# ScalarE multiplies half of each group's first one-hots by the gates

## The edit

In the first round VectorE multiplies only the first four tokens' one-hots of a group by the gates. ScalarE does the other four in place, one operation for each token, with the token's gate as the scale. Two semaphores are new: `hots_marked` (the first one-hots are written) and `hots_weighed` (ScalarE is done), and TensorE waits for the latter too. ScalarE weighs a group two ahead of the one that it copies. The second round is as before.

```diff
@@ -807,6 +807,7 @@
 
                     n = i * 2 + (l * ROUNDS * GROUPS + s)
                     pe.wait_ge(hots_ready, n + 1)
+                    pe.wait_ge(hots_weighed, i * 2 + (l * GROUPS + s + 1))
                     pe.wait_ge(gates_ready, n + 1)
                     for t in range(GROUP):
                         first = t if t < GROUP // 2 else t - 1
@@ -1137,9 +1138,23 @@
                                              mid[s][:, :].rearrange("p (q r i) -> p q i r", q=SPARE, r=QUAD), ACT.Copy
                                              ).then_inc(gates_ready, 1)
 
-                with act.Fori(0, GROUPS // 2) as i:
+                def weigh_hots(i, s):
+
+                    act.wait_ge(hots_marked, i * 2 + (l * GROUPS + s + 1))
+                    for t in range(GROUP // 2, GROUP):
+                        last = nc.scalar.activation(hot1[:, s, t, :], hot1[:, s, t, :], ACT.Copy,
+                                                    scale=pick_t[:, 2, bass.ds(i * (2 * GROUP) + (s * GROUP + t), 1)])
+                    last.then_inc(hots_weighed, 1)
+
+                act.wait_ge(picks_t_ready, l + 1)
+                for s in range(2):
+                    weigh_hots(0, s)
+                with act.Fori(0, GROUPS // 2 - 1) as i:
                     for s in range(2):
                         take_gates(0, i, s)
+                        weigh_hots(i + 1, s)
+                for s in range(2):
+                    take_gates(0, GROUPS // 2 - 1, s)
                 row_gelu(2 * l, 0)
                 for g in range(ROUNDS):
                     q = 2 * l + g
@@ -1457,25 +1472,38 @@
             def peer(l):
                 dve.wait_ge(picks_t_ready, l + 1)
 
-                def hots(g, i, s):
-
-                    dve.wait_ge(gates_full, i * 2 + ((l * ROUNDS + g) * GROUPS + s + 1))
+                def hots(i, s):
+
+                    dve.wait_ge(gates_full, i * 2 + ((l * ROUNDS + 1) * GROUPS + s + 1))
                     tokens = bass.ds(i * (2 * GROUP) + s * GROUP, GROUP)
                     wide = [P, GROUP, ROUND]
                     full = [P, GROUP, NK]
-                    steps.free(tt_op(hot1[:, s, :, :], iota_keys[:, g * ROUND:(g + 1) * ROUND].unsqueeze(1).to_broadcast(wide),
+                    steps.free(tt_op(hot1[:, s, :, :], iota_keys[:, ROUND:2 * ROUND].unsqueeze(1).to_broadcast(wide),
                                      pick_t[:, 0, tokens].unsqueeze(2).to_broadcast(wide), ALU.is_equal))
                     steps.behind(tt_op(hot2[:, s, :, :], iota_keys[:, :].unsqueeze(1).to_broadcast(full),
                                        pick_t[:, 1, tokens].unsqueeze(2).to_broadcast(full), ALU.is_equal))
                     tt_op(hot1[:, s, :, :], hot1[:, s, :, :], pick_t[:, 2, tokens].unsqueeze(2).to_broadcast(wide), ALU.mult
                           ).then_inc(hots_ready, 1)
 
+                def first_hots(i, s):
+                    dve.wait_ge(gates_full, i * 2 + (l * ROUNDS * GROUPS + s + 1))
+                    tokens = bass.ds(i * (2 * GROUP) + s * GROUP, GROUP)
+                    own = bass.ds(i * (2 * GROUP) + s * GROUP, GROUP // 2)
+                    wide, full, half = [P, GROUP, ROUND], [P, GROUP, NK], [P, GROUP // 2, ROUND]
+                    tt_op(hot1[:, s, :, :], iota_keys[:, 0:ROUND].unsqueeze(1).to_broadcast(wide),
+                          pick_t[:, 0, tokens].unsqueeze(2).to_broadcast(wide), ALU.is_equal).then_inc(hots_marked, 1)
+                    tt_op(hot2[:, s, :, :], iota_keys[:, :].unsqueeze(1).to_broadcast(full),
+                          pick_t[:, 1, tokens].unsqueeze(2).to_broadcast(full), ALU.is_equal)
+                    dve.wait_ge(hots_marked, i * 2 + (l * GROUPS + s + 1))
+                    mine = hot1[:, s, 0:GROUP // 2, :]
+                    tt_op(mine, mine, pick_t[:, 2, own].unsqueeze(2).to_broadcast(half), ALU.mult).then_inc(hots_ready, 1)
+
                 dve.wait_ge(h_rows_ready, 2 * l + 2)
                 pairs = GROUPS // 2 // BATCH
                 for r in range(BATCH):
-                    with steps.loop(pairs, 4) as i:
+                    with dve.Fori(r * pairs, (r + 1) * pairs) as i:
                         for s in range(2):
-                            hots(0, i + r * pairs, s)
+                            first_hots(i, s)
                     if r == 0:
                         softmax(l, 1)
                     u_dot(2 * l, 0, r)
@@ -1497,7 +1525,7 @@
                             dve.wait_ge(e_gelu_ready, b * PER_BATCH + (dense_no(l, g) + n + 1))
                             tt_op(e_now, e_now, gate, ALU.mult).then_inc(e_act_ready, 1)
                             if g == 0 and n % 2 == 0:
-                                hots(1, b, n // 2)
+                                hots(b, n // 2)
                             for r in range(n * BATCH // PER_BATCH, (n + 1) * BATCH // PER_BATCH):
                                 if after:
                                     u_dot(*after, r)
```

More of the change, by code:

```diff
@@ L302, in build @@
         vtab_in = [sem(f"vtab_in{i}") for i in range(2)]
-        picks_t_full, picks_t_ready, hots_ready, gates_full, gates_ready = map(
-            sem, ("picks_t_full", "picks_t_ready", "hots_ready", "gates_full", "gates_ready"))
+        picks_t_full, picks_t_ready, hots_ready, hots_marked, hots_weighed, gates_full, gates_ready = map(
+            sem, ("picks_t_full", "picks_t_ready", "hots_ready", "hots_marked", "hots_weighed", "gates_full", "gates_ready"))
         e_dots_full, e_gelu_ready, e_act_ready, vtab_used = map(
```

## What the kernel has to compute

```python
def _peer(h, w_q, sub_keys, u_tab, v_tab):
    ...
    i1 = jnp.take_along_axis(top_i[:, :, 0], best_c // PEER_TOPK, axis=-1)
    i2 = jnp.take_along_axis(top_i[:, :, 1], best_c % PEER_TOPK, axis=-1)
    experts = i1 * N_KEYS + i2
    gates = jax.nn.softmax(best_s, axis=-1).astype(h.dtype)
    ...
        u_sel = u_tab[ec]
        act = jax.nn.gelu(jnp.einsum('tkd,td->tk', u_sel, xc), approximate=False) * gc
        return jnp.einsum('tk,tkd->td', act, v_tab[ec])
```

## The kernel as it stood

| what | value |
|---|---|
| median of 3 runs | 3264.8 us (3262.56 to 3266.19) |
| the profiled execution | 3264.12 us, span 3262.3 us |
| TensorE (PE) busy | 2933.5 us, 90% |
| VectorE (DVE) busy | 2383.0 us, 73% |
| ScalarE (ACT) busy | 471.5 us, 14% |
| GpSimd (POOL) busy | 1497.7 us, 46% |
| PE waiting for DVE's product (line 1470) ahead of the first bank `mid` in the first round | 74.4 us, 31 times |

### One profiled run, no edit

How to read it: one execution, slowest core, us unless ns; L and a number is a source line. 1 busy time by engine, 2 the same in 40 slices (tenths; PEclk the granted TensorE clock), 3 DMA queues, 4 the chain that set the end, 5 groups by cost and what they waited for, 6 DMA issues and landing times. The chain is left out here.

```text
span 3262.3 us, 44639 instructions
## 1 busy us (share of the span) xinstructions
PE 2933.5 (90%) x12846; PEld 2108.3 (65%) x12846; DVE 2383.0 (73%) x4952; ACT 471.5 (14%) x1110; POOL 1497.7 (46%) x1502
## 2 busy tenths in 40 slices
PE   6998876899999999999899897848999999999997
PEld 4776664766767665555577785747676766655554
DVE  2977889988888866667613567599788788676676
ACT  2122111200000000000232215212000000000001
POOL 0000345256665577777400230162555555776774
PEclk7998987999999999999999898879999999999999
DMA  7644325299999999999733340322999999999998
GB/s 280 239 149 181 140 103 190 88 401 407 398 410 405 410 410 410 410 410 410 301 119 108 115 143 15 115 85 91 403 404 404 410 400 404 410 410 410 410 410 324
DMA packets 242902, 957.20 MB, mean 293 GB/s; under 512 B 26953, under 2 KB 27129, under 8 KB 225146
## 3 DMA queue, kind: packets, MB, share of 16 engines
q0 software_dynamic: 147456, 536.94, 41.8%
q1 hardware_dynamic: 95354, 419.17, 33.3%
HBM read 953.90 MB, written 2.10 MB: 293 GB/s over the span
## 5 line engine op out<-in xcount | busy, mean ns | idle before, releaser
L841 PE MATMUL out_e<-weights,mod_rows 128*128 128x512 f32 x2048 | 933.3, 598 | 62.4 <-DVE mod_rows L1498 57.9
L832 PE MATMUL acc<-h_t,weights 128*128 128x256 f32 x4096 | 930.9, 380 | 0.0
L832 PEld LDWEIGHTS acc<-h_t,weights 128*128 128x128 f32 x4096 | 781.2, 191 | 218.5 <-issue 124.1
L473 POOL DMA_INDIRECT v_rows<-in_pk_v,idx_now x512 | 650.2, 1270 | 537.1 <-DVE mod_rows L1449 389.1
L1449 DVE SCALAR_TENSOR_TENSOR mod_rows<-v_rows,acts,mod_rows 128x1024 f32<-128x1024 f32 x512 | 657.5, 1284 | 221.2 <-DMA v_rows<-in_pk_v,idx_now 194.9
L467 POOL DMA_INDIRECT u_rows<-in_pk_u,idx_now x512 | 587.0, 1147 | 246.8 <-issue 155.3
L1432 DVE SCALAR_TENSOR_TENSOR u_rows<-u_rows,h_rows 128x1024 f32<-128x1024 f32 x512 | 625.8, 1222 | 88.5 <-DMA u_rows<-in_pk_u,idx_now 68.6
L841 PEld LDWEIGHTS out_e<-weights,mod_rows 128*128 128x128 f32 x2048 | 376.4, 190 | 471.3 <-issue 372.6
L499 POOL CAST top_f<-top_i 128x64 f32<-128x64 uint32 x32 | 7.6, 238 | 915.4 <-DVEq L1391 902.0
L1150 ACT ACTIVATE mod_rows<-acc 128x256 f32<-128x256 f32 x256 | 95.6, 383 | 1175.6 <-PE acc L832 817.6
L564 PE MATMUL acc<-h_t,weights 128*128 128x256 f32 x1024 | 239.2, 395 | 15.1 <-ACT h_t L972 6.4
(11 more groups left out here) (222 smaller groups left out, 2262.7 us busy)
## 6 DMA issues: line engine op xcount, KB each, us to landing
weights<-in_u_t SPq DMA_DIRECT2D x256, 512.0 KB
weights<-in_pk_v SPq DMA_DIRECT2D x256, 512.0 KB
v_rows<-in_ada SPq DMA_DIRECT2D x34, 1024.0 KB, 6.4
weights<-in_pk SPq DMA_DIRECT2D x32, 1024.0 KB, 4.8
weights<-in_w_qkv SPq DMA_DIRECT2D x24, 1024.0 KB, 4.8
weights<-in_w_in SPq DMA_DIRECT2D x16, 1024.0 KB, 8.4
weights<-in_ada SPq DMA_DIRECT2D x10, 1024.0 KB, 4.9
weights<-in_w_out SPq DMA_DIRECT2D x8, 1024.0 KB, 4.8
```

The lines of the kernel that those rows point to most:

```text
L473: nc.gpsimd.indirect_dma_start(v_rows[:, r % VR, :], None, a["pk_v"], bass.IndirectOffsetOnAxis(ap=idx_now[:, 1, par, r:r + 1], axis=0)).t ...
L832: last = nc.tensor.matmul(acc[s][:, 0:HALF], weights[:, s, k * P:(k + 1) * P], h_t[:, k, :], start=k == 0, stop=k == KB - 1)
L841: last = nc.tensor.matmul(out_e[2 * tt + c][:, :], e_act[:, s, tt * P:(tt + 1) * P], weights[:, s, D + c * 512:D + (c + 1) * 512], start=F ...
```

## Forecast, written ahead of the run

VectorE was taken to bound both first rounds: at most 17.3 us saved, 13.4 after buffer waits, less 2 for the low clock and 1 for the handoff, about 10.4 us. Predicted 3254.4 us, range 3247.5 to 3263.

## On the chip

The edit hardly moved the run time (-0.48%).

| what | before | after |
|---|---|---|
| median, 5 runs of each on the same chip | 3262.56 us (3262.05 to 3266.19) | 3248.89 us (3245.0 to 3250.62) |
| ratio | | 0.9952, 95% interval 0.9937 to 0.9966 |
| the profiled execution | 3264.12 us, span 3262.3 us | 3248.89 us, span 3247.1 us |
| TensorE / VectorE / ScalarE busy | 2933.5 / 2383.0 / 471.5 us | 2931.3 / 2363.8 / 540.3 us |

The kernel is faster by 0.48%. VectorE's busy time fell by 19.2 us and ScalarE's rose by 68.8 us. Lines have moved: 1493, 1495 and 1499 are VectorE's one-hots and its product in the first round, 1145 is ScalarE's product, 1130 ScalarE's copies, 814 the matmuls, 1447 the dot product.

The account below looks back on a forecast made before the run.

Parts of the forecast that it names:

- VectorE without a pause, and what is saved moves the end: Both layers' first-gate stretches: VectorE never pauses, 2.35 us a group; the dense stage behind waits, so savings move the end.
- 0.27 us for each product: VectorE's product with the gates, first rounds: 256 elements fewer save 0.27 us, at most 17.3 us over 64 groups.
- A wait of 0.24 us for the buffer in each four groups, 0.84 us saved: VectorE, first rounds: one group in four waits about 0.24 us for TensorE's buffer, leaving 0.84 us per four, 13.4 in all.
- 1 us off for a handoff to TensorE that waits for two engines: Handoff to TensorE, which now waits for two engines: 1 us taken off the saving.
- 2 us off for the stretches at a low clock, in the second layer: Second layer's stretch, granted clock 0.86: TensorE's matmuls set the pace for part, the shorter product brings nothing there, 2 us off.
- ScalarE's four operations at 1.2 us, done in time: ScalarE, each group: four 64-element operations at 0.3 us, 1.2 us beside its 0.66, done about when VectorE is.
- The way to slower, ScalarE setting the pace at 2.7 us for a group: ScalarE's four operations cost 0.5 us each with waits, 2.7 us a group sets the pace, 3287 us; chance of slower 0.09.

## Afterwards

### Why the prediction was right on VectorE's pace and wrong on the low clock

The main cause: VectorE set the pace of the two first rounds, and its product there went from 0.68 to 0.42 us for each of 64 groups, so the rounds went from 185.1 to 171.6 us (some 10.8 of these 13.5 us are the shorter product alone, 2.7 two short stretches in which TensorE's clock fell before and not after) and the kernel from 3262.6 to 3248.9 us (ratio 0.9952, interval 0.9937 to 0.9966). With VectorE multiplying all eight tokens again and all else of the change kept, the kernel took 3261.55 us, as before (3260.21 us beside it; ratio 1.0007, 0.9998 to 1.0017). Below, "four groups" is the stretch of four groups and one dot product of VectorE; each round has eight of them.

- **VectorE without a pause, and what is saved moves the end: right.** The rounds became 13.5 us shorter and the kernel 13.7. With the change in the second layer alone the kernel took 3256.6 us, 3.9 less than before by the ratio, the two rounds were 4.8 us shorter, and the first layer's round stayed at 92.2 us against 85.1 with the change.
- **0.27 us for each product: right.** In the steady pace the trace has 0.41 to 0.42 us instead of 0.68, and a group now begins 2.08 us after the last, not 2.35.
- **A wait of 0.24 us for the buffer in each four groups, 0.84 us saved: right in the first layer.** The wait is 0.2 us, and four groups with a dot product went from 10.55 to 9.72 us, 0.83 less. That this wait is the next limit was shown by leaving VectorE's product out altogether: the kernel took 3234.0 us, four groups fell by only another 0.88 us, and the wait for the buffer grew from 1.2 to 3.8 us over 24 groups.
- **1 us off for a handoff to TensorE that waits for two engines: right in size.** A loss of this size is seen in the second layer alone, where four groups take 9.88 us instead of 9.72, 1.0 us over the six steady ones. With VectorE multiplying all eight tokens TensorE began 0.24 us after VectorE there, against 0.05 us before, and four groups took 10.72 us instead of 10.53. In the second layer alone the trace has one more register instruction in TensorE's queue between two waits, 32 times and 0.034 us long, probably because the counts of two semaphores differ there and are equal in the first layer. That this instruction is the reason was not tried.
- **2 us off for the stretches at a low clock, in the second layer: wrong. This step failed.** The prediction read a granted clock of 0.86 over 2158 to 2264.5 us of the kernel before as TensorE setting the pace for part of the second layer's round. Most of what this figure lacks to 1.00 is time in which TensorE did nothing. Over its first 21.1 us, up to the round's first matmul at 2179.07, the clock is 0.50 and TensorE idle; then it is 0.78 for 10.2 us, 0.85 for 11.6 us and 1.00 for the last 63.7 us. The first layer has much the same course (0.76, 0.86, 1.00), so the term belonged to both layers or to neither. Two things happened in its stead. In the first four groups of each round, where TensorE comes from a long pause and VectorE waits for it, the shorter product brought little: 0.15 and 0.25 us instead of 0.84. In the second four groups the clock, reckoned as given, was different in the trace after the change, and they gained 2.48 us in the first layer and 1.70 in the second. Before, TensorE had waited 2.96 us for VectorE there, came back at 1.2 instead of 2.4 GHz (granted clock 0.86 over 12.2 us) and needed 3.68 us for a group instead of 2.05; after, it had waited 2.69 us and the clock stayed at 1.00. The Trainium skill says in "TensorE: Matmul & The Clock Gate", section "Part 1: The HAM clock gate", that a hardware monitor watches how busy TensorE is and gates its clock to half or full rate; the trace agrees as to the two levels, with 3.68 and 2.05 us for a group.
- **Did the change keep the clock up? Not shown.** All traces together have twelve such second four groups. With VectorE's whole product the clock fell in four of five. With its half product it fell in two of five: with the change in the second layer alone (3.15 us idle, 11.59 us for the four groups), and with ScalarE's work cut into eight operations (2.55 us idle, 11.54 us). With VectorE's product left out it fell in one of two (5.06 us idle, 11.77 us). Set against steady four groups of the same kernel and layer, a fall cost 1.0 to 1.7 us, and 2.9 us in the last case. Without the two falls in the trace before, the rounds would have become 10.8 us shorter, not 13.5. So up to 2.7 us of the measured gain is the clock, and whether the change or chance made it stays open.
- **ScalarE's four operations at 1.2 us, done in time: right, and cheaper than thought.** They take 1.06 us, and in the first layer they end 0.25 us before VectorE's product. The Trainium skill states in "ScalarE: Activation LUTs", section "What ACT_TABLE_LOAD costs", 186 ns and 0.833 ns for each element for an ACTIVATE, 93 ns for a pointer operand, and an overlap of 93 ns back to back. By that page the estimate is 332 ns alone and 1.05 us for four; the trace has a mean of 336 ns and 1.06 us.
- **The way to slower, ScalarE setting the pace at 2.7 us for a group: not met.** With its work cut into eight operations, 1.80 us for a group, the kernel took 3257.5 us (3260.2 before): ScalarE did set the pace, and a group came to 2.59 us with its share of the dot product. So some 0.7 us more for each group on ScalarE give back most, not all, of the gain.

The sum, term by term, from the traces: the twelve steady "four groups" brought 8.9 us (10.1 in the prediction), the two second ones 4.2 (1.7), the two first ones 0.4 (1.7), 13.5 us in all against 13.4 less 3, 10.4 us. The forecast time, 3254.4 us, was counted from 3264.8 us; with five executions the kernel before stands at 3262.6, which makes up 2.2 of the 5.5 us between it and the measured 3248.9. That the sum without the clock, 10.8 us, lies near the forecast 10.4 is in part luck: 2 us were taken off for the second layer, while the first four groups of both layers together brought 1.3 us less than was reckoned for them.

### What to carry to other kernels

Where one engine without a pause feeds another through two buffers, moving part of its work to an idle third engine gains what is moved, until the return of a buffer (here 4.4 us from take to take) becomes the limit; work out that ring before the sum. A low granted clock averaged over a window says nothing of who sets the pace until the window is cut where TensorE starts: here 21 us of idling at 0.50 made up most of what a mean of 0.86 lacked to 1.00. Behind TensorE gaps of 2.4 to 3.2 us the clock was at half in 6 of 11 cases here, so a gain or loss of it belongs into the range and not into the sum. A third engine has room as long as its operations end before the slowest of the others; its cost goes by the number of operations more than by their elements (1.06 us for four of 64, 1.80 us for eight of 32).

### What the runs showed of the hardware

- The clock did not go by the length of the last idle gap alone. Gaps of 2.55, 2.95, 2.96 (twice), 3.03, 3.15 and 5.06 us were followed by the half clock; gaps of 2.43, 2.69, 2.70, 2.72 and 3.04 us were not.
- With a third wait in TensorE's queue, and VectorE multiplying all eight tokens, four groups took 10.53 us in the first layer, as without it, and 10.72 us in the second, 0.05 us more for each group; VectorE and ScalarE run the same instructions in both layers.
- At the start of the second layer's round, while GpSimd was at work, VectorE's first product took 1.48 us at 256 elements and 1.75 us at 512; the saving of 0.27 us is the same there, but VectorE then waited 1.17 us for TensorE where it had waited 0.75.
